# Attention of a hybrid transformer step: context heads interleaved with latent heads, and each turn one unit later

**Trace summary.** How to read it: one execution, slowest core, us unless ns; L and a number is a source line. 1 busy time by engine, 2 the same in 40 slices (tenths; PEclk the granted TensorE clock), 3 DMA queues, 4 the chain that set the end, 5 groups by cost and what they waited for, 6 DMA issues and landing times.

```text
span 2697.9 us, 47439 instructions
## 1 busy us (share of the span) xinstructions
PE 2622.5 (97%) x18589; PEld 2533.7 (94%) x18589; DVE 1615.2 (60%) x2548; ACT 881.9 (33%) x1445; POOL 290.6 (11%) x248
## 2 busy tenths in 40 slices
PE   7999999999979999999999999999989999999998
PEld 6999999999948999999999999999967799999998
DVE  5797776626585878777764724426667763322335
ACT  5222122523324542211243221125346553221223
POOL 0000000300002400000030000003145530000002
PEclk9999999999999999999999999999989999999999
DMA  8464453322012445545443323224210042222223
GB/s 271 136 181 144 139 156 125 122 69 77 26 32 70 133 129 154 168 135 156 140 140 102 102 77 125 78 78 134 78 44 2 1 140 65 77 77 78 78 76 104
DMA packets 353375, 284.69 MB, mean 106 GB/s; under 512 B 30908, under 2 KB 313656, under 8 KB 353240
## 3 DMA queue, kind: packets, MB, share of 16 engines
q1 hardware_dynamic: 350616, 282.51, 34.6%
q10 hardware_dynamic: 2624, 0.33, 0.1%
HBM read 275.85 MB, written 4.98 MB: 104 GB/s over the span
## 4 chain that ended last, share of the span: by engine, by line
PE 89%; DVE 6%; issue 3%; ACT 1%; DMA 0%; DVEq 0%; SPq 0%; ACTq 0%; POOL 0%; POOLq 0%
PE ps L351 80%; PE ps L2427 1%; PE ps L2440 1%; PE ps L2417 1%; DVE w_lo L326 1%; DVE mod_acc L411 1%; PE ps L2418 1%; DVE x L802 1%; DVE step L1621 0%; DVE a_neg L2525 0%; DVE blocks L1625 0%; DVE pt L2538 0%; DVE mod_t L423 0%; PE ps L2196 0%; DMA x_tok<-in_x_sample_dram 0%
## 5 line engine op out<-in xcount | busy, mean ns | idle before, releaser
L351 PE MATMUL ps<-h_hi,w_hi 128*128 128x320 f32 x3648 | 1134.0, 311 | 5.9 <-DVE h_lo L535 4.2
L351 PE MATMUL ps<-h_hi,w_lo 128*128 128x320 f32 x3648 | 1128.1, 309 | 0.0
L351 PE MATMUL ps<-h_lo,w_hi 128*128 128x320 f32 x3648 | 1127.9, 309 | 0.0
L351 PEld LDWEIGHTS ps<-h_hi,w_hi 128*128 128x128 f32 x3648 | 685.6, 188 | 14.6 <-issue 8.9
L351 PEld LDWEIGHTS ps<-h_lo,w_hi 128*128 128x128 f32 x3648 | 685.6, 188 | 1.0 <-issue 0.5
L351 PEld LDWEIGHTS ps<-h_hi,w_lo 128*128 128x128 f32 x3648 | 685.4, 188 | 0.0
L317 ACT CAST w_hi<-w_raw 128x1024 fp32r<-128x1024 f32 x376 | 374.7, 1045 | 580.8 <-PE ps L351 553.3
L326 DVE TENSOR_TENSOR w_lo<-w_raw,w_hi 128x1024 fp32r<-128x1024 f32 x376 | 453.2, 1246 | 13.2 <-ACT w_hi L317 8.0
L351 PE MATMUL ps<-hid_hi,w_hi 128*128 128x320 f32 x1408 | 437.0, 310 | 0.0
L351 PE MATMUL ps<-hid_hi,w_lo 128*128 128x320 f32 x1408 | 435.1, 309 | 0.0
L351 PE MATMUL ps<-hid_lo,w_hi 128*128 128x320 f32 x1408 | 435.1, 309 | 0.0
(11 more groups left out here) (302 smaller groups left out, 2102.7 us busy)
## 6 DMA issues: line engine op xcount, KB each, us to landing
w_raw<-in_ffn_w_in_dram SPq DMA_DIRECT2D x176, 512.0 KB, 5.2
mod_raw<-in_mod_w_dram SPq DMA_DIRECT2D x64, 1024.0 KB, 5.2
w_raw<-in_ffn_w_out_dram SPq DMA_DIRECT2D x96, 512.0 KB, 4.4
w_raw<-in_even_w_in_dram SPq DMA_DIRECT2D x28, 512.0 KB, 4.3
w_raw<-in_ffn_w_out_dram SPq DMA_DIRECT2D x32, 384.0 KB, 5.3
mod_first<-in_mod_w_dram SPq DMA_DIRECT2D x4, 2048.0 KB, 14.7
w_raw<-in_even_w_out_dram SPq DMA_DIRECT2D x16, 512.0 KB, 4.3
w_raw<-in_odd_w_out_dram SPq DMA_DIRECT2D x16, 512.0 KB, 4.4
```

The lines of the kernel that those rows point to most:

```text
L351: mm = nc.tensor.matmul(ps[:, 4 * s + 2 * n + b, 0:HALF], w[s][:, k, cols], tile_of(v, k)[:, b * HALF:(b + 1) * HALF], start=(first and k ...
```

**Timings so far.**

| | before |
|---|---|
| time, median of 3 (lowest to highest) | 2702.73 us (2701.22 to 2703.03) |
| span of the profiled execution | 2697.9 us |
| TensorE busy, of the span | 2622.5 us (97%) |
| VectorE busy | 1615.2 us (60%) |
| ScalarE busy | 881.9 us (33%) |
| GpSimd busy | 290.6 us (11%) |
| chain that ended last: TensorE's share | 89% |
| last spread of the projection's norm to first matmul of the output projection | 1982.1 to 2156.2 us |

**Task.**

```python
def odd_mixer(h, w_in, w_out, q_norm_w, k_norm_w, ctx_k=None, ctx_v=None):
    q, k, v = _split(h @ w_in, (ATT_Q, ATT_KV, ATT_KV))     # 16 query heads, 4 key/value heads of 64
    q = rmsnorm(q.reshape(b, t, ATT_HEADS, ATT_HD), q_norm_w)
    k = rmsnorm(k.reshape(b, t, ATT_KV_HEADS, ATT_HD), k_norm_w)
    if ctx_k is None:                                       # 128 context tokens: see only each other
        o = block_attention(q, k, v)
    else:                                                   # 512 latent tokens: 128 cached keys + 512 own keys
        q, k = axial_rope(q), axial_rope(k)
        o = block_attention(q, concatenate([ctx_k, k]), concatenate([ctx_v, v]))
    return o @ w_out, k, v
```

**Patch.**

1. The units come in another order: for each block of latent queries, its 16 units with four context units in between, at two places of two.
2. At even steps TensorE issues the scores of unit i+2, then the turn of i-2 (before: i-1), then all values of a pair; at odd steps the turn of i-2 comes ahead of the scores of i+2.
3. ScalarE evicts before its exponential, which now is that of unit i+2 (before: that of unit u). VectorE evicts ahead of the maximum at odd steps and after it at even ones, and ahead of the reciprocal, now that of unit i+1.
4. The cached keys are loaded at the start of the projection and turned and split in its middle. The projection's last group is evicted by ScalarE, not VectorE. The exponential is called once, on one column, before attention. One group's queries are staged ahead of the first unit instead of two, a weight split of ScalarE's moves from before attention to behind it, and the last two rotary tiles are finished inside attention.

```diff
-        ck = over_h("ck", [P, KVH, HD], 6656)
-        ckd = over_h("ckd", [P, KVH, 2, HD], 7680)
+        ck = at("ck", [P, KVH, HD], o_c)
+        ckd = at("ckd", [P, KVH, 2, HD], o_c + 1024)
+        q_ctx = at("q_ctx", [P, 4, P], o_mod_t, F32R)
+        exp_first = at("exp_first", [P, 1], o_c + 3072)
...
+            sp.wait_ge(mod_ready, MOD_ALL)
+            sp.dma_start(ck[:, :, :], ins["cache_k"][0, 0]).then_inc(od_in, 16)
+            sp.dma_start(vals[:, TT, :].rearrange("p (h d) -> p h d", h=KVH), ins["cache_v"][0, 0]).then_inc(od_in, 16)
...
         def pe_odd_2a(pe):
             pe_set_sums(pe, 0, 4)
             pe_set_sums(pe, 1, 5)
+            pe_cached_turn(pe)
 
         def pe_odd_2b(pe):
+            pe.wait_ge(cached, 4)
             pe_set_spread(pe, 0)
 
...
-            pe_swap(pe, 8)
-            pe.wait_ge(vo_out, TT)
-            pe_swap(pe, 9)
...
             act_set_squares(act, 1)
+            act_cached_high(act)
             act_set_root(act, 0, 4)
...
-            act_split(act, g0 + 7, 1)
+            nc.scalar.activation(exp_first[:, :], eps[:, :], ACT.Exp)
+            act.wait_ge(group_mm, g0 + 6)
+            act.wait_ge(group_out, g0 + 5)
+            nc.scalar.copy(proj[:, V0:V0 + 2, :].rearrange("p t (b n) -> p (t b) n", b=2), ps[:, 4:8, 0:HALF]).then_inc(group_out, 1)
+
+        def act_values_out(act):
             for b in range(TT):
                 act.wait_ge(vo_mm, min(2 * (b // 2) + 2, TT))
                 nc.scalar.copy(vals[:, b, :], ps[:, 4 + b // 2, 256 * (b % 2):256 * (b % 2) + KVH * HD]).then_inc(vo_out, 1)
...
-            for p in range(2):
-                dve_set_rec(dve, p)
+            dve_set_rec(dve, 0)
+            dve_cached_low(dve)
+            dve_set_rec(dve, 1)
...
-            dve_take_group(dve, g0 + 5, 1, ODD_TILES[5][0])
             dve_set_scale(dve, 4)
-            for v in range(8, 10):
-                dve_sin(dve, v)
...
-        UNITS = TT * AH
+        PAIRS = []
+        GROUP_ORDER = []
+        for n in range(1, TT):
+            PAIRS += [(n, 0, 0), (n, 0, 1), (n, 1, 0), (n, 1, 1), (0, n - 1, 0), (n, 2, 0), (n, 2, 1), (0, n - 1, 1), (n, 3, 0), (n, 3, 1)]
+            GROUP_ORDER += [(n, 0), (n, 1), (0, n - 1), (n, 2), (n, 3)]
+        UNITS = 2 * len(PAIRS)
...
             def scores(u):
-                if u % 4 == 0:
-                    pe.wait_ge(q_low, u // 4 + 1)
+                n, kv, half = PAIRS[u // 2]
+                g = GROUP_ORDER.index((n, kv))
+                if u == units_of(g)[0]:
+                    pe.wait_ge(q_low, g + 1)
                 after(pe, at_p, u - 1)
-                h = u % AH
+                q = q_st[:, 4 * kv + 2 * half + u % 2, :] if n else q_ctx[:, 2 * half + u % 2, :]
                 o = 2 * (u % 2) * 512
-                pieces = ((o, 0, P),) if u < AH else ((o, P, P + HALF), (o + 512, P + HALF, P + T))
+                pieces = ((o, P, P + HALF), (o + 512, P + HALF, P + T)) if n else ((o, 0, P),)
                 for c, k0, k1 in pieces:
-                    nc.tensor.matmul(psf[:, c:c + k1 - k0], q_st[:, h, :], keys_a[:, h // 4, k0:k1], start=True, stop=False)
-                    mm = nc.tensor.matmul(psf[:, c:c + k1 - k0], q_st[:, h, :], keys_b[:, h // 4, k0:k1], start=False, stop=True)
+                    nc.tensor.matmul(psf[:, c:c + k1 - k0], q, keys_a[:, kv, k0:k1], start=True, stop=False)
+                    mm = nc.tensor.matmul(psf[:, c:c + k1 - k0], q, keys_b[:, kv, k0:k1], start=False, stop=True)
                 mm.then_inc(at_s, 1)
 
             def turn(u):
                 pe.wait_ge(at_norm, u + 1)
                 after(pe, at_ta, u)
-                after(pe, at_td, u - AH)
-                for i in range(1 if u < AH else 5):
+                after(pe, at_td, latents_before(u))
+                for i in range(1 if is_ctx(u) else 5):
                     o = 4 * 512 + (i * P if i < 3 else 512 + (i - 3) * P)
                     mm = nc.tensor.transpose(psf[:, o:o + P], pr[u % 4][:, i * P:(i + 1) * P], ident[:, :])
                 mm.then_inc(at_t, 1)
 
-            def values(p, chunks):
-                n, kv = p // 8, (p % 8) // 2
-                last = 0 if n == 0 else 4
+            def values(p):
+                n, kv, half = PAIRS[p]
+                chunks = range(5 if n else 1)
                 pe.wait_ge(at_ta, 2 * p + 2)
-                after(pe, at_td, 2 * p + 2 - AH)
-                if p % 4 == 0 and n:
-                    pe.wait_ge(at_lo, 2 * (n - 1) + (p % 8) // 4 + 1)
-                o = 6 * 512 + (p % 8) * P
+                after(pe, at_td, latents_before(2 * p + 2))
+                if p % 4 == 0:
+                    after(pe, at_lo, p // 4 - 1)
+                o = (6 + (p // 4) % 2) * 512 + (p % 4) * P
                 for i in chunks:
                     for s in range(2):
                         mm = nc.tensor.matmul(psf[64 * s:64 * s + HD, o:o + P], vals[:, (i + 1 if n else 0), kv * HD:(kv + 1) * HD],
-                                              pt[2 * (p % 2) + s][:, i, :], start=(i == 0), stop=(i == last))
-                if chunks[-1] == last:
-                    mm.then_inc(at_o, 1)
+                                              pt[2 * (p % 2) + s][:, i, :], start=(i == 0), stop=(i == chunks[-1]))
+                mm.then_inc(at_o, 1)
 
             pe.wait_ge(kd_in, 128)
             pe.wait_ge(tn_out, OUT0 + 10)
             for u in range(2):
                 scores(u)
-            pe.wait_ge(rope_sin, 10)
-            for u in range(UNITS + 3):
-                if u == 4:
-                    pe_cached_turn(pe)
-                if u + 2 == AH:
-                    pe.wait_ge(cached, 4)
-                if u + 2 < UNITS:
-                    scores(u + 2)
-                if 0 <= u - 1 < UNITS:
-                    turn(u - 1)
-                p = (u - 3) // 2 if u % 2 else (u - 4) // 2
-                if p < 0:
-                    continue
-                if u % 2:
-                    values(p, (0,) if p < 8 else (0, 1, 2))
-                elif p >= 8:
-                    values(p, (3, 4))
+            pe_swap(pe, 8)
+            pe.wait_ge(vo_out, TT)
+            pe_swap(pe, 9)
+            for i in range(UNITS + 3):
+                if i % 2 == 0:
+                    if i + 2 < UNITS:
+                        scores(i + 2)
+                    if 0 <= i - 2 < UNITS:
+                        turn(i - 2)
+                    if i == 4:
+                        pe.wait_ge(rope_sin, 10)
+                    if i >= 4:
+                        values((i - 4) // 2)
+                else:
+                    if 0 <= i - 2 < UNITS:
+                        turn(i - 2)
+                    if i + 2 < UNITS:
+                        scores(i + 2)
...
         def act_attention(act):
             def stage(g):
-                if g < KVH:
-                    act.wait_ge(tn_out, OUT0 + 2 * g + 4)
+                n, kv = GROUP_ORDER[g]
+                if n == 0:
+                    act.wait_ge(tn_out, OUT0 + 2 * kv + 4)
+                elif n == 1:
+                    act.wait_ge(roped, 2 * (2 * kv + 4))
+                    act.wait_ge(kb_ready, KVH)
+                    act.wait_ge(ko_mm, 1)
                     act.wait_ge(vo_mm, TT)
-                    act.wait_ge(kb_ready, KVH)
-                else:
-                    act.wait_ge(roped, 2 * len(ROPED))
-                    act.wait_ge(at_s, 4 * g - 12)
+                if g >= 5:
+                    act.wait_ge(at_s, units_of(g - 5)[-1] + 1)
...
-            for g in range(2):
-                stage(g)
-            for u in range(UNITS + 4):
-                if u == 5:
-                    act_cached_high(act)
-                if u < UNITS:
-                    exps(u)
-                if 0 <= u - 2 < UNITS:
-                    evict(u - 2)
-                if u % 4 == 1 and u // 4 + 2 < TT * KVH:
-                    stage(u // 4 + 2)
-                if u % 8 == 3 and u >= 11:
-                    output((u - 11) // 8)
+                for (tiles, cols), src in out_pieces(k):
+                    cp = nc.scalar.copy(h_hi[:, tiles, cols], src)
+                cp.then_inc(at_hi, 1)
+
+            stage(0)
+            act_values_out(act)
+            for u in range(2):
+                exps(u)
+            stage(1)
+            for i in range(UNITS + 4):
+                if 0 <= i - 2 < UNITS:
+                    evict(i - 2)
+                if i + 2 < UNITS:
+                    exps(i + 2)
+                if i % 4 == 1 and i // 4 + 2 < len(GROUP_ORDER):
+                    stage(i // 4 + 2)
+                if i % 8 == 3 and i >= 11:
+                    output((i - 11) // 8)
+            act_split(act, GROUPS["odd_out"] + 1, 1)
...
+            stage(0)
             for u in range(2):
                 maxima(u)
-            for u in range(UNITS + 4):
-                if u == 3:
-                    dve_cached_twice(dve)
-                if u == 6:
```

(131 more changed lines are left out.)

**After the run.** New time over old: 1.0156, so slower.

| | before | after |
|---|---|---|
| time, median (lowest to highest, runs) | 2702.08 us (2701.22 to 2703.03, 4) | 2743.86 us (2741.31 to 2746.65, 4) |
| ratio, 95% interval | | 1.0156 (1.0144 to 1.0169): slower |
| span of the profiled execution | 2697.9 us | 2742.2 us |
| first scores of attention to first matmul of the output projection | 1990.45 to 2156.24: 165.8 us | 1987.88 to 2198.57: 210.7 us |

The kernel became 41.8 us slower, where 25 us less was forecast. The span grew by 44.3 us, and attention alone by 210.7 - 165.8 = 44.9 us: the loss is there. The first scores did move nearer to the end of the projection: 4.68 us after its last spread (1983.20 us) instead of 8.34 (1982.11 us).

What follows compares the result with a forecast made beforehand. The prediction held that in attention no engine is full and one unit's dependency chain sets the pace, above a floor of 1.64 us. Gains 21 + 11 + 2 less 7 and 2 gave 25 us: 2678 us, range 2668 to 2691.

Steps and rivals of the forecast that it cites:

- Latent units: Attention's 64 latent units: forecast at 1.85 us each instead of 2.18, gaining 21 us.
- a floor from busy times: Least time of a latent unit in attention, from VectorE's busy time and equal weight loads: 1.64 us.
- takes normalisation off TensorE's path: In attention, a turn one step later, behind ready work, frees TensorE from GpSimd's normalisation; part of the 21 us gain.
- The way it could end slower: Attention: VectorE and TensorE wait for each other every odd step, 2.6 us a unit, 2726 us; slower had chance 0.03.
- Context units: The 16 context units, interleaved among latent units in attention: about 0.7 us each instead of 1.4, gaining 11 us.
- Start: Before the first scores of attention: staging one group instead of two, with moved swaps and split, gains 2 us.
- the longer lag at the end: End of attention: a longer lag, counted together with the cached turn inside the projection, costs 2 us.
- Clock: Start of attention: TensorE, idle before, runs some five latent units at half clock, 3.3 us each, losing 7 us.

**Why the prediction was wrong.**

**The main cause.** The change put VectorE's low parts of queries and outputs on the path of TensorE's odd-step turn. (A value is split in two: ScalarE makes the rounded high part, and VectorE takes it from the value to get the low part.) ScalarE makes the high parts behind the exponential of the unit whose maximum VectorE has just taken, so VectorE stands still for them (40.9 us in 28 waits, before 3.1); and the low parts, urgent for nobody, stand ahead of the maximum and the eviction that the next turn needs (turns waited 39.0 us for evictions, before 6.5), with the next scores behind that turn. Moving only VectorE's low parts one step later in its order gave 2701.03 us, where the changed kernel took 2743.86 and the one before 2702.08: the whole loss. Two runs tell its two parts apart. ScalarE's high parts ahead of its exponential, with nothing else moved, removed the waits for them and gave 2719.01 us (24.9 us); the low parts one step later on top of that gave 2698.12 us (20.9 us more, with turns waiting 4.8 us for evictions instead of 21.9). So both parts are real, but their sizes are not cleanly split: with the waits gone the queries' low parts ran beside GpSimd and took 33.3 us instead of 18.7, in front of the instructions that the turn needs.

**Latent units: 1.85 us each instead of 2.18, 21 us gained. This step failed.** The prediction took a floor from busy times (1.64 us of VectorE a unit) and placed the new time between it and the old one, because the later turn "takes normalisation off TensorE's path". Neither half held.

Normalisation was not on TensorE's path. In the latent part of the kernel before, 2015 to 2156 us, these are all of TensorE's waits, 6.9 of 141 us, and none is for GpSimd:

```profile
PE ps L2427 <- DVE pt L2538: 6.5, 17, 0.7
PE ps L2417 <- ACT tmp_a L2484: 0.2, 1, 0.2
PE ps L2440 <- DVE pt L2538: 0.2, 1, 0.2
```

GpSimd and VectorE waited much, but TensorE didn't wait for them. It was nearly full with its own instructions: where the trace before lists no wait at all, two latent units took it 4.05 us, 2.03 each, at a granted clock of 1.00, while its weight loads were busy 76%.

```profile
2063.57 0.41 PE L2417 MATMUL ps<-keys_a,q_st 128*128 128x320 f32 x1
...
2067.62 0.41 PE L2417 MATMUL ps<-keys_a,q_st 128*128 128x320 f32 x1
```

So the floor of 1.64 was too low. In the new order the same work of two units took 3.63 us, 1.82 each, where TensorE didn't wait. That is read in the kernel after, from the turn at 2091.06 us (0.73 us long, x5) to the turn after next, again at a clock of 1.00:

```profile
2094.69 0.76 PE L2463 MATMUL ps<-ident,tmp_b 128*128 128x128 f32 x5
```

The forecast of 1.85 thus asked for a TensorE that practically never waits. An estimate from these figures: the new order could gain (2.03 - 1.82) x 64 = 13 us by the denser sequence of TensorE's instructions, and the rest of the 21 only by taking away waits. It brought new ones instead: 39.0 us for evictions. From the output of the first eight units (2021.60 us) to that of the ninth eight (2185.48 us), eight units took 20.5 us on average, 2.56 us each, latent and context units mixed. Even with the stall gone, the fastest kernel (high parts ahead and low parts one step later) took 2698.12 us, 20 us over the forecast of 2678. TensorE's turns still waited 8.0 us there for ScalarE's evictions and 4.8 us for VectorE's, and its scores 5.5 us for queries. What would remove these was not tested.

In the Trainium skill, "Trainium Architecture — The Big Picture", section "Inside one NeuronCore", each engine has its own instruction stream and they meet only through semaphores. The trace agrees: VectorE's maximum and eviction stood behind a low part that waited 1.50 us for ScalarE. The eviction's own input, the turn, was ready at about 2088.7 us, and it started at 2090.38.

**The way it could end slower was named, but priced too low and held unlikely.** The prediction said that VectorE and TensorE might wait for each other at every odd step, for 2726 us, and gave slower a chance of 0.03. With scores ahead of the turn, and the maximum ahead of the eviction, at odd steps too, the time was 2718.09 us, 25.8 us less. So the odd-step order is part of the stall: it passes VectorE's delay on to the scores. It is not the root, since with the low parts moved it is 5.2 us better than the even-step order (2701.03 against 2706.23 us). What was overlooked was which instruction stands ahead of which when ScalarE's exponential moves two units on; the diff showed it.

**Context units: 0.7 us instead of 1.4, 11 us gained. Not gained.** With the loops in the order of before and the heads interleaved, the kernel took 2702.82 us, no gain. The 1.4 was itself low: a stretch of 25 us over 16 units is 1.56 each. In the trace of that run two outputs, 16 units, follow each other in 31.5 us (2035.80 to 2067.32 us), 1.97 us a unit, where the kernel before has 165.8 / 80 = 2.07 over all. If its 12.8 latent units of 16 still take 2.18 us, that leaves (31.5 - 27.9) / 3.2 = 1.1 us for a context unit; this is an estimate. The start, which the sum left out, takes that back: the first scores are 29.0 us ahead of the first output (1991.40 to 2020.45 us), against 16.7 us before. Of these 12.3 us, 5 to 6 us are no loss, since the first eight units are now latent ones: 8 x (2.18 - 1.56), or with the prediction's 1.4, 8 x (2.18 - 1.4). The other 6 to 7 us are, and TensorE waited 5.0 us there, in two waits, for VectorE's evictions. These are estimates; the run doesn't separate the sizes.

**Start: 2 us gained by the staging of one group.** Right in kind, and larger: 8.34 - 4.68 = 3.7 us from the last spread to the first scores. Against it stands the cached keys' turn inside the projection, put with the longer lag at the end at 2 us: the last spread came 1.1 us later (1983.20 against 1982.11 us).

**Clock: the first latent units at half speed, 7 us lost. Wrong in its course.** The granted clock was still 1.00 to 1997 us, fell for some 7 us (0.51 from 1997 to 2004 us, after TensorE had waited 2.24 us and while it waited 4.11), and then fell again and again: of the ten stretches of 20 us from 1990 to 2190 us, nine have a mean below 1.00. The mean was 0.89 over 210 us, which is some 46 us at half speed; before, it was 0.93 over 166 us, some 23 us at half speed, all of it ahead of 2015 us. What TensorE does at half speed it would do at full speed in half the time, so the extra 23 us cost at most some 12 of the 44.9 us that attention lost; that is an estimate, and no run isolated it. The traces speak for the clock as a follower of the stall: the eight units between 2083.97 and 2103.80 us ran at a full 1.00 and still took 19.83 us, while those between 2064.53 and 2083.97 us took 19.44 at 0.89, and in the kernel with the high parts ahead and the low parts one step later the mean over attention was 0.96. The Trainium skill, "TensorE: Matmul & The Clock Gate", part 1, has the throttled state as the default, which activity releases; the trace agrees where it can be read step by step: after the thin last steps of attention the output projection began at 1.2 GHz, and 3.3 us later, of dense work, it ran at 2.4.

**What to carry to other kernels.**

Where engines run fixed orders in step, write down for each instruction that another engine waits for what stands ahead of it, and move work that nobody needs yet (staging for later groups, the low half of a finished output) behind it. A producer on one engine and its consumer on another, issued at the same step, are in lock-step as soon as the producer stands behind something that depends on the consumer's own last result; one step of distance cost nothing here and was worth 43 us. Before forecasting a gain from shorter waits, add up the waits of the engine on the critical path: TensorE waited 6.9 of 141 us here, whatever the others waited. And take its pace from a stretch without waits (2.03 us a unit), since a busy share, of its weight loads (1.64) or of another engine, only bounds the gain from above, and loosely.

**What the runs showed of the hardware that was not expected.**

TensorE's clock can fall again and again in the middle of a busy stage. In the kernel after, whose dense stretches are parted by gaps of up to 4.1 us, stretches of 20 us of attention had a mean granted clock between 0.75 and 1.00, and the output projection began at the lower of the two levels, 1.2 GHz, its first matmuls 0.27 us apart instead of 0.145, after TensorE had waited 1.95 us for the last low part:

```profile
2198.57 0.63 PE L351 MATMUL ps<-h_hi,w_hi 128*128 128x320 f32 x1 [1.95 <-DVE h_lo L2585]
...
2199.00 0.47 PE L351 MATMUL ps<-h_lo,w_hi 128*128 128x320 f32 x1
...
2199.27 0.47 PE L351 MATMUL ps<-h_hi,w_lo 128*128 128x320 f32 x1
...
2201.90 0.30 PE L351 MATMUL ps<-h_hi,w_hi 128*128 128x320 f32 x1
...
2202.04 0.31 PE L351 MATMUL ps<-h_lo,w_hi 128*128 128x320 f32 x1
```

The same VectorE instruction takes more than twice as long beside GpSimd. The low part of two heads' queries, which reads both inputs from SBUF, took 0.42 us where GpSimd stood still (a pair 0.85 us at 2098.59 us in the changed kernel) and about 0.9 us where it normalised meanwhile (a pair 1.81 us in the kernel with ScalarE's high parts ahead), and GpSimd's normalisation beside it took 1.49 us instead of 1.25. The low part of outputs, which reads one input from PSUM, took 0.28 us for 128x128 either way. So a wait that is taken away can come back in part as longer instructions.
